# GpSimd makes one low weight part at three entries of a two-layer transformer trunk

**Profile.** One profiled execution on the slowest core, in us unless ns is written; L12 is line 12 of the kernel. 1 busy time (PEld: TensorE's weight loads), 2 busy tenths in 40 slices (PEclk: granted clock), 3 DMA queues, 4 the chain that ended last, 5 costly groups with the idle time before them and its releaser, 6 DMA issues.

```text
span 2450.9 us, 28446 instructions
## 1 busy us (share of the span) xinstructions
PE 2397.9 (98%) x11121; PEld 1985.9 (81%) x11121; DVE 1801.0 (73%) x2150; ACT 1244.9 (51%) x2078; POOL 52.0 (2%) x82
## 2 busy tenths in 40 slices
PE   6999999999999999999999999999999999999999
PEld 5887888877888888888887878878788888888887
DVE  8968887878888778778697887767786455455554
ACT  4375565566444444534446575664653443443442
POOL 2100000001000000000001000000100000000000
PEclk9999999999999999999999999999999999999999
DMA  9978877956989888888795876656795555555555
GB/s 388 415 273 290 324 286 275 351 199 244 359 340 340 317 305 325 308 306 331 285 355 203 335 278 241 240 207 232 281 360 183 189 184 194 190 188 191 188 189 172
DMA packets 150485, 665.27 MB, mean 271 GB/s; under 512 B 16880, under 2 KB 17360, under 8 KB 120912
## 3 DMA queue, kind: packets, MB, share of 16 engines
q1 hardware_dynamic: 150352, 663.46, 74.2%
HBM read 661.30 MB, written 2.10 MB: 271 GB/s over the span
## 4 chain that ended last, share of the span: by engine, by line
PE 80%; DVE 8%; ACT 7%; DMA 3%; issue 2%; SPq 0%; POOL 0%; ACTq 0%; DVEq 0%; POOLq 0%
PE main L385 22%; PE main L383 22%; PE main L384 22%; DVE w_lo L1221 3%; DVE acc L1235 2%; ACT w_hi L848 2%; PE main L397 2%; PE main L399 2%; PE main L398 2%; PE tr L468 2%; DMA w_raw<-w 1%; ACT st_a L888 1%; PE tr L660 1%; ACT st_b L874 1%; PE tr L510 1%
## 5 line engine op out<-in xcount | busy, mean ns | idle before, releaser
L848 ACT ACTIVATE w_hi<-w_raw 128x1024 fp32r<-128x1024 f32 x800 | 842.6, 1059 | 962.8 <-DMA w_raw<-w 959.6
L1221 DVE TENSOR_TENSOR w_lo<-w_raw,w_hi 128x1024 fp32r<-128x1024 f32 x800 | 968.9, 1222 | 421.5 <-ACT w_hi L848 418.0
L383 PE MATMUL main<-w_hi,hT_hi 128*128 128x512 f32 x1840 | 732.8, 398 | 0.1
L385 PE MATMUL main<-w_hi,hT_lo 128*128 128x512 f32 x1840 | 718.4, 390 | 0.0
L384 PE MATMUL main<-w_lo,hT_hi 128*128 128x512 f32 x1840 | 716.4, 389 | 0.0
L1235 DVE SCALAR_TENSOR_TENSOR acc<-ada_raw,c_act,acc 128x2048 f32<-128x2048 f32 x165 | 387.4, 2348 | 36.6 <-DMA ada_raw<-ada 35.4
L385 PEld LDWEIGHTS main<-w_hi,hT_lo 128*128 128x128 f32 x1840 | 345.6, 188 | 73.6
L384 PEld LDWEIGHTS main<-w_lo,hT_hi 128*128 128x128 f32 x1840 | 346.3, 188 | 71.0 <-issue 1.2
L383 PEld LDWEIGHTS main<-w_hi,hT_hi 128*128 128x128 f32 x1840 | 346.1, 188 | 70.8 <-issue 1.4
L383 PE MATMUL main<-w_hi,mid_hi 128*128 128x512 f32 x960 | 375.5, 391 | 0.0
L385 PE MATMUL main<-w_hi,mid_lo 128*128 128x512 f32 x960 | 373.8, 389 | 0.0
(11 more groups left out here) (236 smaller groups left out, 1749.1 us busy)
## 6 DMA issues: line engine op xcount, KB each, us to landing
w_raw<-w SPq DMA_DIRECT2D x800, 512.0 KB, 4.1
ada_raw<-ada SPq DMA_DIRECT2D x208, 1024.0 KB, 6.9
qT<-ada SPq DMA_DIRECT2D x16, 1024.0 KB, 9.9
gate<-bias_rows SPq DMA_DIRECT2D x4, 1024.0 KB, 6.3
xs<-x SPq DMA_DIRECT2D x1, 2048.0 KB, 8.1
out<-xs SPq DMA_DIRECT2D x3, 512.0 KB, 5.8
out<-xs SPq DMA_DIRECT2D x2, 256.0 KB, 2.5
st_a<-lamb SPq DMA_DIRECT2D x1, 256.0 KB, 9.2
```

The lines of the kernel that those rows point to most:

```text
L383: pe.matmul(acc_ps[:, :], hi[:, kt, tc], w_hi[:, s, wc], start=(kt == 0), stop=False)
L385: last = pe.matmul(acc_ps[:, :], lo[:, kt, tc], w_hi[:, s, wc], start=False, stop=(kt == PK * pairs - 1))
L848: act.activation(w_hi[:, s, :], w_raw[:, s, :], ACT.Copy).then_inc(hi_done, 1)
L1221: dve.tensor_tensor(w_lo[:, s, :], w_raw[:, s, :], w_hi[:, s, :].bitcast(F32), ALU.subtract).then_inc(lo_done, 1)
```

**Old kernel.**

- median of 3 runs: 2451.81 us (2448.53 to 2453.15)
- the profiled execution: 2452.71 us, its span 2450.9 us
- TensorE busy: 2397.9 us (98%)
- VectorE busy: 1801.0 us (73%)
- ScalarE busy: 1244.9 us (51%)
- GpSimd busy: 52.0 us (2%)
- low parts of weights, line 1221: 800, 1222 ns each

**Task.**

```
def rms_norm(t, gain):
    y = t32 * lax.rsqrt(jnp.mean(t32 * t32, axis=-1, keepdims=True) + NORM_EPS)
    return (y * gain.astype(jnp.float32)).astype(t.dtype)

def modulate(h, shift, scale):
    return h * (1.0 + scale[:, None, :]) + shift[:, None, :]
...
    # layer 0: dilated window attention; layer 1: shared K/V, differential attention
        h = modulate(rms_norm(x, norm_g[layer, 0]), shift_t, scale_t)
        ...
        x = x + gate_t[:, None, :] * y
        h = modulate(rms_norm(x, norm_g[layer, 1]), shift_m, scale_m)
        x = x + gate_m[:, None, :] * sq_relu_mlp(h, mlp_w1[layer], mlp_w2[layer])
```

**Modification.** At each of the three entries, the low part of the third weight piece of the chunk is made by GpSimd, from `w_raw` and `w_hi` to `w_lo` as before, between its staging of unit 1 and that of unit 3. GpSimd waits on `hi_done` for it and raises a new semaphore, `lo_given`. VectorE leaves the piece out at its old place. In front of the low part of the fourth piece, behind the steps that the side table has there, it waits on `lo_given` and raises `lo_done` in the third piece's name. The piece numbers come from the table `ENTRIES`.

```diff
--- before.py
+++ after.py
@@ -95,6 +95,8 @@
 SUM_AT = {1: 5, 2: 3, 3: 1}
 DRAIN = 2
 HOLD = 4
+GIVEN = 2
+ENTRIES = (160, 416, 544)
 
 ADA_WO = after((0, 2), first=3)
 ADA_GATE = after((1, 3, 5, 7), (0, 2, 4, 6), (0, 2, 4, 6))
@@ -222,6 +224,7 @@
         raw_in = [sem(f"raw_in{s}") for s in range(SLOTS)]
         hi_done = sem("hi_done")
         lo_done = sem("lo_done")
+        lo_given = sem("lo_given")
         mm_done = sem("mm_done")
         ada_in = [sem(f"ada_in{s}") for s in range(ADA_SLOTS)]
         ada_start_in = [sem(f"ada_start_in{s}") for s in range(len(ada_start))]
@@ -1255,12 +1258,21 @@
                         chained(ins)
                 ins.then_inc(ada_used, 1)
 
-            def chunk(ch, pieces, side=None, ada=(), kt0=0, totals=(acc,)):
+            def take_given():
+
+                dve.wait_ge(lo_given, n["given"].up())
+                dve.sem_inc(lo_done, 1)
+
+            def chunk(ch, pieces, side=None, ada=(), kt0=0, totals=(acc,), given=None):
 
                 for j in range(pieces + 1):
                     for step in (side or {}).get(j, ()):
                         step()
-                    if j < pieces:
+                    if j == given:
+                        n["w"].up()
+                    elif j < pieces:
+                        if given is not None and j == given + 1:
+                            take_given()
                         split()
                         if (ch, j) in ada:
                             at = kt0 + ada.index((ch, j))
@@ -1722,7 +1734,7 @@
             def mlp(sections, g, ada, first_ada, kt0, gate_at):
 
 
-                chunk(0, PIECES, arrive(sections, g, soon=bool(ada)))
+                chunk(0, PIECES, arrive(sections, g, soon=bool(ada)), given=GIVEN)
 
                 def mid(c):
 
@@ -1764,7 +1776,7 @@
             for ch in range(4):
                 chunk(ch, PIECES, {4: [invert_rms], 5: [rope(8, 2)],
                                    8: [move_tile1(qT[:, (ch - 1) * MAPS:ch * MAPS, :], 8, 2)]} if ch else
-                      arrive((S_SCALE_T1, S_SHIFT_T1), 2, True), ADA_Q)
+                      arrive((S_SCALE_T1, S_SHIFT_T1), 2, True), ADA_Q, given=None if ch else GIVEN)
             causal = [mask_scores(m, masks[:, 3, :]) for m in range(MAPS)]
 
             kv_ada = [(c - 4, j) for c, j in ADA_Q] + ADA_V
@@ -1862,20 +1874,26 @@
             stage(range(2), head_rows)
             n["hT"].up(2)
 
-            def arrive(updates):
-
+            def arrive(updates, base):
+
+                number = base + GIVEN + 1
+                s = (number - 1) % SLOTS
                 for t in range(T):
                     n["hT"].up(2)
                     pool.wait_ge(x_rstd, updates + t)
                     pool.wait_ge(hT_full, n["hT"].n - 2)
                     pool.tensor_scalar(stx[:, 1, :], xs[:, t, cols(1, NC)], rstdx[:, t:t + 1], 1.0, ALU.mult,
                                        ALU.mult).then_inc(staged, 1)
+                    if t == 0:
+                        pool.wait_ge(hi_done, number)
+                        pool.tensor_tensor(w_lo[:, s, :], w_raw[:, s, :], w_hi[:, s, :].bitcast(F32),
+                                           ALU.subtract).then_inc(lo_given, 1)
                 stage(range(HOLD, PIECES), x_rows)
 
-            arrive(2)
-            arrive(4)
+            arrive(2, ENTRIES[0])
+            arrive(4, ENTRIES[1])
             n["hT"].up(PIECES)
-            arrive(6)
+            arrive(6, ENTRIES[2])
 
 
 def kernel(**inputs):
```

**Effect.** The edit hardly moved the run time (+0.23%).

| | before | changed |
|---|---|---|
| median, 21 runs of each | 2449.90 us | 2455.12 us |
| ratio, 95% interval | | 1.0023 (1.0018 to 1.0029) |
| the profiled execution (span) | 2452.71 us (2450.9) | 2452.45 us (2450.6) |

The change costs 5.2 us where 5.4 us had been forecast. One of the 21 executions of the changed kernel took 8728 us, a slow state that the ratio leaves out; the median of the other 20 is 2455.07 us. The two profiled executions are of equal length all the same, and one must not conclude from them that nothing happened: the one before had two stretches at low clock far from the entries, at 111 to 117 and at 1428 to 1434 us, that the later one does not have (the earlier trace rows stands at the start of the second). So all that follows is measured inside an entry, as distance from VectorE's first reciprocal there. For the first MLP that is 577.86 before and 575.92 after.

What follows compares the result with a forecast made beforehand. TensorE's matmul chain, busy 98% of the span, bounds the kernel. Entry delays of 2.8 us plus 2.6 us of low clock add 5.4 to 2452.71, giving 2458.1; less 0.9 to the median, 2457.2 us, range 2452 to 2462.5.

Steps and rivals of the forecast that it cites:

- The bound, and what is removed: TensorE bounds; removing VectorE's 1.22 us low part per entry gains nothing at MLPs, at most 0.8 us at query projection.
- The token: VectorE's increment telling TensorE piece 3 is ready comes behind reciprocal and staging; alone makes third piece 0.9 to 1.4 us late.
- L: Delay of TensorE's third piece at an entry; forecast 1.7 us at each MLP.
- GpSimd's operation: New 128x1024 two-input subtraction on GpSimd at each entry; forecast 2.2 us, between 2.0 and 4.0 us.
- The block: GpSimd's operation holds VectorE's sum in `leave(1)` by 1.65 us; 1.1 us hidden by ScalarE's work, 0.55 us taken as unhidden.
- The slack: Tile 1 at an MLP entry absorbs 0.8 us of the third piece's delay; loss is L minus 0.8, 0.9 us.
- The clock: Longer TensorE idle at MLP entries drops it to 1.2 GHz; two falls at 1.3 us each, 2.6 us.
- (a): Rival: GpSimd's reading holds nobody up enough to matter, clock falls at one more entry at most; 2.6 us, 2454.4; chance 0.33.
- (b): Rival: freed VectorE time arrives, nothing lost at MLPs, up to 0.8 us gained at query projection; 2451.0 us; chance 0.04.
- (d): Rival: the change saves and costs nothing, as VectorE only waits elsewhere; 2451.8 us; chance 0.05.
- (c): Rival: GpSimd's operation becomes the bound at 4.0 us, deciding from 3.5 us on; 12 us, 2464; chance 0.08.
- the 0.2%: Whole kernel: smallest difference a measurement was taken to tell from no change, 4.9 us, border 2456.7 us.

Runs made afterwards that it cites:

- psum_early_filled: Changed kernel with leave()'s sum reading PSUM, TensorE told before unit 1's low halves, and 4, 8, 6 useless matmuls in the wait; 1.0003 of the kernel before.
- before_filled: Kernel before the change, with 3, 7 and 5 useless matmuls ahead of TensorE's wait for the third piece at the three entries; 0.9997 of the kernel before.
- psum_sum: Changed kernel, but leave()'s product stays in PSUM, so the sum reads one input from PSUM and one from SBUF; 1.0004 of the kernel before.
- after_filled: Changed kernel with 10, 12 and 12 useless matmuls on TensorE ahead of its wait for the third piece; 1.0012 of the kernel before.
- early_token: Changed kernel with VectorE's wait for GpSimd and the increment moved ahead of the low halves of unit 1; 1.0014 of the kernel before.
- token_alone: Kernel before, VectorE making the low part at its old place, GpSimd's operation left out, TensorE told only behind the reciprocal; 1.0012 of the kernel before.

**Why the prediction was right, and where it was not.**

**The bound, and what is removed.** Right: the best case is nothing at the MLPs, because the fourth piece's own low part is next; TensorE waits for it 0.85 us before the change and 0.42 us in psum_early_filled. At the query projection the 0.8 us did not come either. There I had said that the fourth piece waits for nothing; that held only because the low clock made TensorE late. In before_filled, at full clock, it waits 0.51 us for its own low part there too. And GpSimd's low part comes no sooner than VectorE's at the first MLP (it ends 7.36 us behind the reciprocal, VectorE's ended at 7.13) and little sooner at the query projection (7.72 against 8.10 us).

**The token.** Its delay was forecast right (L = 1.7 us; measured 9.32 minus 7.61 = 1.71), as the sum of two errors. It comes with the start of the staging, 0.36 us earlier than I took, and at the query projection ahead of the copy; and it starts from a reciprocal that is 0.89 us late, where I took 0.55 us. That the two cancel is luck.

**GpSimd's operation.** Forecast 2.2 us, measured 2.38. The "GPSIMD Engine Reference" of the Trainium skill (section 3.1) gave 2.25 us as an estimate; the trace is 0.13 us above it.

**The block.** The term that was mis-sized: 1.65 us forecast by columns, 1.92 us measured, 0.89 us on the path instead of 0.55. The rule of the Trainium skill ("SBUF — State Buffer", who interferes with whom) gave 0.8 us and was the better estimate. The traces agree with it: with two inputs in SBUF VectorE is held until GpSimd's subtraction has ended (the sum takes 1.92 us more, and 0.83 us more beside half the columns), with one of them in PSUM it is not (0.69 us in psum_sum). The 0.41 us that I scaled up were no price per column. Of the two low parts in the earlier trace rows the first, at 578.46, took its usual 1.22 us, though GpSimd's staging had begun at 578.12; the second is the held one:

```profile
L1221 DVE TENSOR_TENSOR w_lo<-w_raw,w_hi x1: 1632/1632/1632, 579.6 to 579.6; 128x1024 fp32r<-128x1024 f32 x1
```

GpSimd ended at 580.16, 0.48 us behind VectorE's first low part. These rows fit two engines that take turns: GpSimd held by the first, then the second by GpSimd, which had only some 0.4 us left to do. No run was made for this.

**The slack.** The loss at an MLP was forecast as L minus 0.8, 0.9 us, and measured as 0.87 us (13.26 minus 12.39) and 0.90 us (13.28 minus 12.38), from after_filled at full clock. The formula left out a second path: the blocked sum delays ScalarE's split of the fourth piece by the same 0.89 us. In the changed kernel both arrive together, so the number fits; that is luck. The two do not add up, the later one counts. early_token, which shortens only the token's path, keeps the 0.9 us; token_alone and psum_sum, where the token is late and the sum is not blocked, lose nothing at the first MLP. So it is the block that costs the 0.9 us. At the query projection the forecast of 1.0 us was made for a low clock before and after: the profiles show 1.2 us for that case (15.10 minus 13.87), and 0.8 us at full clock in both (13.79 minus 12.99).

**The clock.** Right in mechanism, and in size as far as the runs can tell: 2.6 us forecast; after_filled gives 2.7 us by the ratios (with wide intervals) and 1.3 us at each MLP in the profiles. The mean granted clock agrees: it is 0.9974 over the 20 executions of the changed kernel that count, 0.9992 over 60 of before, taken with the experiments, and 0.9995 over the 11 of after_filled. In the profile after, the stretches at low clock of one entry lack 1.7 us of full clock, and 0.0018 of 2450 us is 4.4 us. That is, by my estimate, two to three falls more in each execution, where I had counted two. The length of the wait alone does not decide: over the profiles the clock fell at waits of 1.83, 2.32, 2.50 and 2.94 us and stayed up at 2.06, 2.34 and even 3.14 us, and in the executions of the changed kernel its mean runs from 0.995 to 0.999. That is why two profiled executions of equal length can hide a difference of 5 us.

**Rivals.** (a), that GpSimd holds nobody up, is refuted by the 2.61 us. Its 2.6 us, (b) and (d) also lie outside the interval, which is 4.4 to 7.1 us. (c) did not occur: 2.38 us is under the 3.5 us from which it decides. The forecast lay at the 0.2% that it took for the border of what can be told from no change. The result, 0.23%, lies there too, but with some 20 executions of each kernel its interval of 0.18 to 0.29% leaves out no change.

**What to carry to other kernels.**

Before work is moved to an idle engine, look at what it reads and what runs beside it: 2.4 us of a GpSimd operation on SBUF made a two-input operation of VectorE 1.9 us longer, and the chain to TensorE went through that one. And look at what TensorE waits for next: here no variant that gave VectorE's work away was faster than before. If it must be, give VectorE's operation an input in PSUM or make GpSimd's shorter than the slack. And a count that another engine's wait depends on should be raised as soon as the work is done; once behind an unrelated wait, it inherits that wait.

**What was not expected of the hardware.**

A matmul engine kept busy with products nobody needs won back 1.3 us at each MLP's entry of a kernel in which VectorE and GpSimd stood as in the changed one to 0.03 us. An increment that follows an operation in VectorE's queue does not wait for that operation: TensorE went on 0.09 us behind the staging's start, with 0.4 us of the staging still to run. At the query projection the kept copy stands between the staging and the increment too, and it began at 1320.45, when TensorE had been at its third piece since 1320.14:

```profile
1320.45 0.68 DVE L1469 COPY work<-tr 128x512 f32<-128x512 f32 x1
```
